# Weighting v for both scan directions as it leaves PSUM, with the forward copy passing through DRAM

**Trace summary.** How to read it: one execution, slowest core, us unless ns; L and a number is a source line. 1 busy time by engine, 2 the same in 40 slices (tenths; PEclk the granted TensorE clock), 3 DMA queues, 4 the chain that set the end, 5 groups by cost and what they waited for, 6 DMA issues and landing times.

```text
span 1223.9 us, 21034 instructions; the slowest of 8 cores (1214.3 to 1223.9 us)
## 1 busy us (share of the span) xinstructions
PE 1036.8 (85%) x6402; PEld 529.7 (43%) x6402; DVE 841.9 (69%) x1968; ACT 613.7 (50%) x1171; POOL 635.4 (52%) x598
## 2 busy tenths in 40 slices
PE   4777869898889999962357777899999999999996
PEld 0244536455554444431245454344444444444442
DVE  0137656777668778768658885588888888745766
ACT  0055544435346566645749998765566556410000
POOL 1456257026006787865815876655555555435454
PEclk9879988999999999985569999999999999999998
DMA  8989975625100010122214874365555654333332
GB/s 228 231 236 225 230 231 182 216 72 189 35 1 27 36 40 31 48 78 85 90 40 149 194 190 136 97 82 74 69 70 76 77 72 52 69 105 104 116 125 86
DMA packets 105518, 137.57 MB, mean 112 GB/s; under 512 B 50240, under 2 KB 58816, under 8 KB 105408
## 3 DMA queue, kind: packets, MB, share of 16 engines
q1 hardware_dynamic: 51792, 112.51, 29.2%
q0 software_dynamic: 51600, 23.06, 16.0%
q10 hardware_dynamic: 2016, 0.67, 0.3%
HBM read 136.20 MB, written 23.07 MB: 130 GB/s over the span
## 4 chain that ended last, share of the span: by engine, by line
PE 60%; DVE 12%; ACT 10%; issue 8%; DMA 6%; POOL 3%; SPq 1%; DVEq 0%; ACTq 0%; POOLq 0%
PE pball L953 24%; PE pball L995 11%; PE pball L778 7%; DMA s_arena<-w_ada 4%; PE pball L695 4%; PE pball L785 3%; PE pball L681 3%; ACT s_arena L1248 3%; DVE s_arena L1465 2%; DVE s_arena L1463 2%; ACT s_arena L1230 1%; ACT s_arena L1210 1%; PE pball L554 1%; DMA s_Sb<-w_ada 1%; POOL s_arena L1906 1%
## 5 line engine op out<-in xcount | busy, mean ns | idle before, releaser
L953 PE MATMUL pball<-s_arena 128*128 128x512 bf16 x1344 | 290.6, 379 | 1.7 <-ACT s_arena L1248 1.7
L953 PEld LDWEIGHTS pball<-s_arena 128*128 128x128 bf16 x1344 | 131.4, 98 | 160.1 <-issue 2.0
L1874 POOL TENSOR_SCALAR s_arena<-s_arena,s_mod 128x512 bf16<-128x512 f32 (+1 forms) x136 | 107.2, 802 | 136.9 <-PE pball L695 70.3
L995 PE MATMUL pball<-s_arena 128*128 128x512 bf16 x672 | 145.4, 379 | 0.0
L1286 ACT ACTIVATE s_xt<-pball,s_fcb,s_fcw 128x512 f32<-128x512 f32 x112 | 86.7, 779 | 72.1 <-PE pball L953 71.3
L1983 POOL TENSOR_TENSOR s_arena<-s_xt 128x512 bf16<-128x512 f32 x56 | 71.3, 1272 | 91.9 <-ACT s_xt L1277 88.5
L778 PE MATMUL pball<-s_arena 128*128 128x512 bf16 x512 | 118.2, 383 | 0.0
L695 PE MATMUL pball<-s_arena 128*128 128x512 bf16 x400 | 114.4, 398 | 0.0
L1785 DVE SCALAR_TENSOR_TENSOR s_xt<-pball,s_fcw,s_xt 128x504 f32<-128x504 f32 x112 | 82.3, 738 | 43.4 <-ACT s_xt L1286 42.5
L681 PE MATMUL pball<-s_arena 128*128 128x512 bf16 (+1 forms) x416 | 108.3, 388 | 0.9 <-DVE s_mod L1525 0.9
L995 PEld LDWEIGHTS pball<-s_arena 128*128 128x128 bf16 x672 | 65.7, 98 | 78.8
(11 more groups left out here) (279 smaller groups left out, 2176.9 us busy)
## 6 DMA issues: line engine op xcount, KB each, us to landing
s_arena<-xoT SPq DMA_DIRECT2D x12, 2048.0 KB, 12.9
s_arena<-w_up POOLq DMA_DIRECT2D x42, 256.0 KB, 5.1
s_arena<-w_ada SPq DMA_DIRECT2D x4, 2048.0 KB, 26.9
s_arena<-w_ada SPq DMA_DIRECT2D x32, 256.0 KB, 7.2
s_arena<-xT SPq DMA_DIRECT2D x4, 2048.0 KB, 11.1
s_xt<-x SPq DMA_DIRECT2D x16, 512.0 KB, 5.4
x1s<-s_arena SPq DMA_DIRECT2D x16, 512.0 KB, 2.9
s_arena<-x1s SPq DMA_DIRECT2D x16, 512.0 KB, 3.6
```

The source lines that it names most:

```text
L953: mm = pe.matmul(PB[2 * ((u + 3) % 4) + w], lhsT=w_up[fc % NWU][:, w, k, :], rhs=h2T[:, k, g * 512:(g + 1) * 512], start=(k == 0), stop=(k ...
L995: mm = pe.matmul(PB[b + hlf], lhsT=gT[fc][:, i * 128:(i + 1) * 128], rhs=w_dn[fc][:, hlf * 512:(hlf + 1) * 512], start=(fc == 0), stop=(fc ...
L1874: ins = pool.tensor_scalar(out=hTs[HB[sl]][:, k, g * W:(g + 1) * W], in0=xin[:, k, :], scalar1=mod[:, 8 + k, vec:vec + 1], scalar2=mod[:, ...
```

**Starting point.**

- median of 3 runs: 1223.96 us (1222.51 to 1225.94)
- the profiled execution: 1225.41 us, span 1223.9 us
- own segment: about 358 to 536 us of the span
- last GpSimd normalisation of the own segment (the chain, L1906): 541.39, lasting 3.14 us
- steps of the chunk states: about 545 to 609 us
- granted clock of TensorE: 1.00 in 460 to 500, 0.54 in 540 to 580, 0.50 in 580 to 630
- busy in 460 to 500: PE 40.00, DVE 30.21, ACT 25.43, POOL 30.59 of 40 us
- busy in 540 to 580: PE 10.99, DVE 29.36, ACT 15.68, POOL 21.01 of 40 us
- forward weighting in the state stage (L1655, DVE): x16, 14.8 us
- backward weighting in the state stage (L1936, POOL): x16, 16.7 us
- scaling of w_out (L1925 and L1927, POOL): x8 each, 8.9 and 18.8 us

**Computes.**

```python
px = einsum('bld,dn->bln', hx, w_in)           # u, v of the gMLP; q, k, v, o and gates of the mLSTM
q, k = split(silu(dwconv3(px_qk)))             # 4 heads of 128
# for each direction, over chunks of 128 tokens:
s   = einsum('bhtd,bhsd->bhts', qc, kc) * w_intra
num = einsum('bhts,bhse->bhte', s, vc) + w_state[..., None] * einsum('bhtd,bhde->bhte', qc, C)
den = s.sum(-1) + w_state * einsum('bhtd,bhd->bht', qc, n)
h   = num / maximum(abs(den), exp(-m_t))[..., None]
C   = w_old * C + einsum('bhs,bhsd,bhse->bhde', w_k, kc, vc)
n   = w_old * n + einsum('bhs,bhsd->bhd', w_k, kc)
# y = head_norm([gmlp_out, h_fwd + h_bwd]) * [1, sigmoid(o)];  z = y @ w_out;  layer norm;  ConvFFN
```

**Modification.** In the own segment ScalarE no longer copies v: it writes a forward-weighted copy with four scaled copies of one head each into one of three small buffers, from which it is stored to a DRAM tensor. VectorE writes the backward-weighted copy from the same bank, after the `ya_stats` of the chunk. The matmuls that take that bank next wait for it. After the segment four loads bring the forward copy back. The weighting in the stage of the chunk states is gone from VectorE and GpSimd. The 129th column of a head is replaced by a bf16 copy of the factors, `GWb`, and a matmul of one column of its own.

```diff
         for pr in range(NT // 2):
+            store_vw(2 * pr)
             store_og(2 * pr)
+            store_vw(2 * pr + 1)
             store_ya(2 * pr)
             store_og(2 * pr + 1)
             store_ya(2 * pr + 1)
...
         sp.wait_ge(s_vps, NSLT + 64)
+        sp.wait_ge(s_kps, NK0 + 32)
+        for b in range(3):
+            sp.wait_ge(s_vwst[b], 16 * len(range(b, NT, 3)))
+        for j in range(4):
+            sp.dma_start(out=ARENA[:, A_KTOK + 2048 * j:A_KTOK + 2048 * (j + 1)].rearrange("p (a n) -> p a n", a=4),
+                         in_=vws_d[4 * j:4 * j + 4].rearrange("a p n -> p a n")).then_inc(s_vwl[j], 16)
...
         def uvo_mm(i, q, c0):
             pe.wait_ge(s_vev, q - 1)
+            pr, o = (q - NSLT) // 8, (q - NSLT) % 8
+            if o == 6:
+                pe.wait_ge(s_vwr, 2 * pr + 1)
+            elif o == 0 and pr:
+                pe.wait_ge(s_vwr, 2 * pr)
...
             for d, c in enumerate((j, NT - 1 - j)):
-                if d:
-                    pe.wait_ge(s_vwr, j + 1)
-                else:
-                    pe.wait_ge(s_vwf, min(2 * j + 1, NT) if j < 8 else NT)
+                if d == 0:
+                    pe.wait_ge(s_vwl[j // 4], 16)
                 for h in range(4):
-                    mm = pe.matmul(PB[...][:, (h % 2) * 256:(h % 2) * 256 + 129], lhsT=ktok[...], rhs=vw[d][:, c, h, :], ...)
+                    mm = pe.matmul(PB[...][:, (h % 2) * 256:(h % 2) * 256 + 128], lhsT=ktok[...], rhs=vw[d][:, c, h, :], ...)
+                    mm = pe.matmul(PB[...][:, (h % 2) * 256 + 128:(h % 2) * 256 + 129], lhsT=ktok[...], rhs=GWb[:, c, 4 * d + h:4 * d + h + 1], ...)
...
-        def v_copy(i, q):
+        def v_forward(i, q):
             act.wait_ge(s_vps, q + 1)
             if i == 0:
-                act.wait_ge(s_mdl, NGO)
-            act.activation(out=vext[:, i, :, 0:128], in_=PB[2 + q % 2].rearrange("p (a b) -> p a b", b=128), func=AF.Copy).then_inc(s_vev, 1)
+                act.wait_ge(s_gm[4], 1)
+                act.wait_ge(s_st, 2 * NG + 2)
+            if i >= 3:
+                act.wait_ge(s_vwst[i % 3], 16 * (i // 3))
+            for h in range(4):
+                ins = act.activation(out=vst[i % 3][:, h, :], in_=PB[2 + q % 2][:, h * 128:(h + 1) * 128], func=AF.Copy, scale=GW[:, 2, i, h:h + 1])
+            ins.then_inc(s_vev, 1)
...
+        def v_backward(i):
+            q = NSLT + 8 * (i // 2) + 4 + 2 * (i % 2)
+            dve.wait_ge(s_vev, q + 1)
...
+            dve.tensor_tensor(out=vbw[:, i, :, :], in0=PB[2 + q % 2].rearrange("p (a b) -> p a b", a=4),
+                              in1=GW[:, 2, i, 4:8].unsqueeze(2).to_broadcast([128, 4, 128]), op=ALU.mult).then_inc(s_vwr, 1)
...
             qk_taps(e0 + 2)
             gate_u(i0)
             ya_stats(i0)
+            v_backward(i0)
             qk_taps(e0 + 3)
             gate_u(i1)
             ya_stats(i1)
+            v_backward(i1)
...
         for j in range(NT - 1):
-            if j < 8:
-                v_weight(j)
-                v_weight(NT - 1 - j)
...
-        for c in range(NT - 1, -1, -1):
-            if c % 2 == 1 and c < 15:
-                if c == 13:
-                    pool.wait_ge(s_bce, 1)
-                w_out_scale((13 - c) // 2)
-            pool.wait_ge(s_vwf, 2 * (NT - 1 - c) + 2 if c >= 8 else NT)
-            pool.tensor_tensor(out=vext[:, c, :, :], in0=vext[:, c, :, :], in1=GW[:, 2, c, 4:8].unsqueeze(2).to_broadcast([128, 4, 129]), op=ALU.mult).then_inc(s_vwr, 1)
+        pool.wait_ge(s_bce, 1)
+        for k in range(7):
+            w_out_scale(k)
```

More of the change, by code:

```diff
@@ L112, in build_nc @@
     og_d = nc.dram_tensor("og_s", [NT, 128, 512], F32).ap()
+    vws_d = nc.dram_tensor("vw_s", [NT, 128, 512], BF16).ap()
     def sb(name, shape, dt=F32):
@@ L160, in build_nc @@
     ktok = ARENA[:, A_KTOK + 16384:A_KTOK + 24576].rearrange("p (a b) -> p a b", a=NT)
-    vext = ARENA[:, A_KTOK + 24576:A_KTOK + 24576 + NT * 4 * 129].rearrange("p (a b c) -> p a b c", a=NT, b=4)
+    vbw = ARENA[:, A_KTOK + 24576:A_KTOK + 24576 + NT * 512].rearrange("p (a b c) -> p a b c", a=NT, b=4)
+    GWb = sb("gwb", [128, NT, 8], BF16)
     PA = ARENA32[:, A_PA // 2:A_PA // 2 + 5136]
@@ L226, in build_nc @@
     SB = ARENA[:, 0:NT * 1032].rearrange("p (c a b) -> p c a b", c=NT, a=8)
-    vw = [ARENA[:, A_KTOK:A_KTOK + NT * 516].rearrange("p (a b c) -> p a b c", a=NT, b=4), vext]
+    vw = [ARENA[:, A_KTOK:A_KTOK + NT * 512].rearrange("p (a b c) -> p a b c", a=NT, b=4), vbw]
+    vst = [ARENA[:, A_PA + 8224 + i * 512:A_PA + 8736 + i * 512].rearrange("p (a b) -> p a b", a=4) for i in range(3)]
     w_out = ARENA[:, 16512:24704].rearrange("p (k n) -> p k n", k=8)
@@ L335, in build_nc @@
     s_oin = sem("own_edge_and_gate_matmuls")
-    s_vwf = sem("v_weighted_forward")
+    s_vwst = [sem("v_forward_%d_stored" % i) for i in range(3)]
+    s_vwl = [sem("v_forward_%d_landed" % i) for i in range(4)]
     s_vwr = sem("v_weighted_backward")
@@ L442, in store_og, with store_vw @@
             sp.dma_start(out=og_d[i], in_=og_t[i % 2]).then_inc(s_ogst[i % 2], 16)
+        def store_vw(i):
+            sp.wait_ge(s_vev, NSLT + 8 * (i // 2) + 5 + 2 * (i % 2))
+            sp.dma_start(out=vws_d[i], in_=vst[i % 3].rearrange("p a b -> p (a b)")).then_inc(s_vwst[i % 3], 16)
         for pr in range(NT // 2):
+            store_vw(2 * pr)
             store_og(2 * pr)
+            store_vw(2 * pr + 1)
             store_ya(2 * pr)
@@ L853, in kv_mm @@
             for d, c in enumerate((j, NT - 1 - j)):
-                if d:
-                    pe.wait_ge(s_vwr, j + 1)
-                else:
-                    pe.wait_ge(s_vwf, min(2 * j + 1, NT) if j < 8 else NT)
+                if d == 0:
+                    pe.wait_ge(s_vwl[j // 4], 16)
                 for h in range(4):
-                    mm = pe.matmul(PB[4 * (j % 2) + 2 * d + h // 2][:, (h % 2) * 256:(h % 2) * 256 + 129], lhsT=ktok[:, c, h * 128:(h + 1) * 128], rhs=vw[d][:, c, h, :], start=True, stop=True)
+                    mm = pe.matmul(PB[4 * (j % 2) + 2 * d + h // 2][:, (h % 2) * 256:(h % 2) * 256 + 128], lhsT=ktok[:, c, h * 128:(h + 1) * 128], rhs=vw[d][:, c, h, :], start=True, stop=True)
+                    mm = pe.matmul(PB[4 * (j % 2) + 2 * d + h // 2][:, (h % 2) * 256 + 128:(h % 2) * 256 + 129], lhsT=ktok[:, c, h * 128:(h + 1) * 128], rhs=GWb[:, c, 4 * d + h:4 * d + h + 1], start=True, stop=True)
                 mm.then_inc(s_kv, 1)
@@ L864, in pe_prog @@
         pe.wait_ge(s_vev, NSLT + 64)
+        pe.wait_ge(s_vwr, NT)
         pe.wait_ge(s_kta, NK0 + 32)
@@ L889, in num_den @@
                 pe.wait_ge(s_Sb, NT)
-                pe.wait_ge(s_vwr, NT)
             for d in range(2):
@@ L893, in num_den @@
                     n = d * 4 + h
-                    pe.matmul(PB[5 + d][:, h * 128:(h + 1) * 128], lhsT=Pm[c % 2][d][:, h, :], rhs=vw[d][:, c, h, 0:128], start=True, stop=False)
+                    pe.matmul(PB[5 + d][:, h * 128:(h + 1) * 128], lhsT=Pm[c % 2][d][:, h, :], rhs=vw[d][:, c, h, :], start=True, stop=False)
                     pe.matmul(PB[5 + d][:, h * 128:(h + 1) * 128], lhsT=qkT[:, h, cs], rhs=SB[:, c, n, 0:128], start=False, stop=True)
-                    pe.matmul(PB[7][:, n:n + 1], lhsT=Pm[c % 2][d][:, h, :], rhs=vw[d][:, c, h, 128:129], start=True, stop=False)
+                    pe.matmul(PB[7][:, n:n + 1], lhsT=Pm[c % 2][d][:, h, :], rhs=GWb[:, c, n:n + 1], start=True, stop=False)
                     mm = pe.matmul(PB[7][:, n:n + 1], lhsT=qkT[:, h, cs], rhs=SB[:, c, n, 128:129], start=False, stop=True)
@@ L1039, in own_exps @@
             act.activation(out=GW[:, 2, :, :], in_=li, func=AF.Exp)
+            act.activation(out=GWb[:], in_=li, func=AF.Exp)
             act.activation(out=GW[:, 1, :, :], in_=bb, func=AF.Exp, bias=LN_KSCALE)
@@ L1173, in act_prog @@
             qk_center(e0 + 2)
-            v_copy(i0, q0 + 4)
+            v_forward(i0, q0 + 4)
             qk_silu(e0 + 1)
@@ L1180, in act_prog @@
             qk_silu(e0 + 2)
-            v_copy(i1, q0 + 6)
+            v_forward(i1, q0 + 6)
             og_tanh(i1, q0 + 7)
@@ L1605, in gate_u @@
             ins.then_inc(s_ya, 1)
+        def v_backward(i):
+            q = NSLT + 8 * (i // 2) + 4 + 2 * (i % 2)
+            dve.wait_ge(s_vev, q + 1)
+            if i == 0:
+                dve.wait_ge(s_mdl, NGO)
+                dve.wait_ge(s_gm[4], 1)
+            dve.tensor_tensor(out=vbw[:, i, :, :], in0=PB[2 + q % 2].rearrange("p (a b) -> p a b", a=4),
+                              in1=GW[:, 2, i, 4:8].unsqueeze(2).to_broadcast([128, 4, 128]), op=ALU.mult).then_inc(s_vwr, 1)
         def ya_stats(i):
@@ L1651, in diag_rows @@
             ins.then_inc(s_diag, 1)
-        def v_weight(c):
-            dve.tensor_tensor(out=vw[0][:, c, :, :], in0=vext[:, c, :, :], in1=GW[:, 2, c, 0:4].unsqueeze(2).to_broadcast([128, 4, 129]), op=ALU.mult).then_inc(s_vwf, 1)
         def state_step(j):
@@ L1670, in dve_prog @@
```

(3 more changed lines are left out.)

**Outcome.** The edit hardly moved the run time (-0.47%).

The kernel takes 1220.6 us after the change against 1225.98 us before, both the median of 18 runs. The ratio is 0.9953, with a 95% interval of 0.9941 to 0.9965, that is 5.7 us faster. The forecast was 1225 us within 1215 to 1235 us, as a change of nearly nothing with slower likelier than faster.

The account below looks back on a forecast made before the run. The prediction took TensorE to bound the own segment and hand-overs between engines the state stage. Its +14.5 us and -13.2 us summed to +1.3 us, for a forecast of 1225 us within 1215 to 1235 us.

Parts of the forecast that it names:

- +14.5 us: Own segment: total growth claimed, from TensorE's waits of 13 us, ScalarE's copies 0.5 us and a further wait of 1 us.
- The 4.1 us of pair 0: Own segment, pair 0: TensorE stands about 4.1 us until VectorE's product behind the even chunk's ya statistics is done.
- The 1.8 us of the even pairs: Own segment, sized on pair 6: TensorE stands about 1.8 us for VectorE's product, counted three times.
- the 1.2 us of the odd pairs: Own segment, odd pairs: 0.45 us of transposes lie between, so TensorE stands 1.2 us, counted three times.
- 13 us was forecast: Own segment, pairs 0 to 6: TensorE's waits for VectorE's product, 4.1 + 3 x 1.8 + 3 x 1.2 us.
- the steps were to gain 15.7 us: State stage, steps 1 to 14: from 54 us to 38.5 us at 2.75 us a step, given as -15.7 us.
- the stage 13.2 us: State stage, net: -15.7 us of the steps, less about 2.5 us for a later step 1, giving -13.2 us.
- forecast sum of +1.3 us: Whole kernel: +14.5 us in the own segment and -13.2 us in the state stage.
- The opening of the state stage: Start of the state stage: step 1 begins about 2.5 us later, behind the forward v's load from DRAM.
- 0.5 us on the path: Own segment: ScalarE's four small copies in place of one add 0.5 us.
- second wait in each pair: Own segment: the next pair's wait on the odd chunk, perhaps 1 us in all.
- two terms of like size: Own segment's growth of +14.5 us against the state stage's gain of -13.2 us.

**Why the prediction was wrong.**

**The cause of the measured outcome.** The change costs 13.2 us in the own segment (177.9 to 191.1 us) and gives 18.7 us in the stage of the chunk states (75.0 to 56.3 us), in means of the eight cores. The sum, -5.5 us, is about the measured gain (ratio 0.9953, interval 0.9941 to 0.9965, or -5.7 us). The cost is TensorE waiting for its PSUM bank until VectorE's backward product is done; the gain is the weightings that are gone from the steps, less a load from DRAM ahead of them. Each half was shown by a run of its own. With the backward product moved ahead of the other VectorE work of its chunk, and everything else as in the change, the own segment was back to 179.3 us. With both weightings left out of the kernel before, the state stage fell to 53.2 us and the kernel's time by 1.85%. With the loads of the change issued ahead of the last three stores, its state stage fell from 56.3 to 51.8 us.

**The own segment: right mechanism, size nearly right, in part by luck.** The prediction said that TensorE would have to wait for a bank until VectorE had finished the chunk's statistics and then the product, and that all of it would be on the path, +14.5 us. From TensorE's first product of the segment to the end of GpSimd's last normalisation on core 7 it was +12.6 us (186.2 to 198.8). The 4.1 us of pair 0 measured 4.04 us. The 1.8 us of the even pairs was 1.24 us, the 1.2 us of the odd pairs 0.8 us. Pairs 0 to 6 sum to 10.1 us, where 13 us was forecast, and pair 7, which the forecast left out, adds 1.1 us. The forecast also left out TensorE's clock, and that made up for most of the difference. Behind the 4 us wait in pair 0, the granted clock of core 7 was 0.50 of full speed in 374 to 377 us, that is 1.2 GHz, and sixteen products took 6.00 us in place of 3.6: 2.4 us more. On core 0, whose wait was 3.89 us, the clock stayed at 1.00 (381 to 385 us) and they took 3.61 us; on core 3 behind the same 3.89 us they took 6.30 us. Core 0 is the exception: its own segment is the shortest of the eight, 188.6 us, where the other seven have 191.0 to 191.7. The Trainium skill, "TensorE: Matmul & The Clock Gate", section "Why this matters for your kernels", says that idle gaps between bursts of matmuls put the engine back to its slower clock; by that rule the gap costs more than itself, and the trace agrees on seven cores and not on core 0. In the run with the product moved forward one wait of 1.8 to 2.0 us was left, and the sixteen products behind it took 3.61 us on cores 0, 1, 6 and 7 and 5.30 us on cores 2 to 5.

**The state stage: the step that failed.** The prediction took every step for eight casts, 2.5 us, plus a whole hand-over of 0.25 us, 2.75 us, and so 38.5 us for fourteen; the steps were to gain 15.7 us and the stage 13.2 us. The term that was mis-sized is this step: it measured 2.47 us. The casts and hand-overs don't follow each other in every step. There are two copies of the state, and while ScalarE casts one, VectorE updates the other, so two steps together take one group of casts, one group of updates and one hand-over each way: 2.46 + 0.23 + 2.17 + 0.09 = 4.95 us in the chain of core 7. From the first update of step 1 to the last of step 14 core 7 took 54.5 us before (549.81 to 604.36) and takes 34.2 us (560.51 to 594.74): -20.3 us in place of -15.7. With six casts a step in place of eight, the same sum fell below VectorE's own pace, 2.16 us of work and 0.17 us between the groups, and a step took 2.33 us. The error of 4.6 us in this term is by itself enough to turn the forecast sum of +1.3 us negative.

**The opening of the state stage: right.** The prediction said that the first load of the forward copy, issued behind the last stores, would delay step 1 by 2.5 us. From the end of GpSimd's last normalisation to step 1 it was 12.6 us against 9.6 us, +3.0 us. With the loads issued ahead of the last three stores it was 7.7 us, and the state stage 51.8 us: the detour through DRAM costs 4.9 us there, part of which is hidden in the comparison with before, where two weightings stood in the opening.

**The small terms.** ScalarE's four scaled copies of v took 1.14 us a chunk against 0.60 us for the one copy, +0.54 us of ScalarE's time; the forecast had 0.5 us on the path in all, and no run shows that part alone. The Trainium skill, "VectorE: DVE Perf Modes", section "The TRN2 errata — SBUF-src ops pay a fixed extra latency per instruction", has a cost per ScalarE instruction from PSUM of 172 cycles and one per element at 1.2 GHz, which gives, as an estimate, 0.57 us for one copy of 512 columns and 1.0 us for four of 128; the trace agrees within 0.15 us. The forecast's second wait in each pair, 1 us in all, did not occur on core 7: its eight waits are one in each pair.

**What the range and the chances missed.** The time, 1220.6 us, lies in the range, but the chance was placed wrong: 0.38 on slower and 0.25 on faster, for two terms of like size that were each known to a few microseconds. On core 7 the cost was put 1.9 us too high, the gain of the steps 4.6 us too low and the opening 0.5 us too low, so that +1.3 us became -4.7 us (12.6 - 17.3); the two large errors went the same way.

**What stays open.** The last 1.4 us between the run with the product moved forward and the segment before (179.3 against 177.9 us) stand beside the one wait left, in pair 0, and its clock: the segment is 178.4 to 179.0 us on the four cores whose products kept their 3.61 us, and 179.7 to 180.1 us on the other four. No run took that wait away. Nor was the new order of the w_out scalings tried alone. Why the first stage, ahead of the own segment, differs by up to 13.6 us from core to core wasn't tried.

**What to carry to other kernels.**

When a value gets a second reader of its PSUM bank, put that read ahead of all other work of its engine that isn't needed sooner: with the same 0.7 us product a chunk the segment grew by 13.2 us behind the statistics, and by 1.4 us in front of them. When two engines pass a double-buffered state to and fro, count two steps as one string of work of each engine plus a hand-over each way, compare it with two strings of either engine alone, and take the longest. Here that was 4.95 us for two steps and not 5.5; with two casts fewer, VectorE alone set it, 2.33 us a step. And look for short pauses in the chain, since a view that joins pieces can hide them. Where an added wait of several microseconds falls in a stretch that TensorE sets, add to the upper end of its price the products behind it at half clock.

**What the runs showed of the hardware.**

A wait of 3.9 to 4.0 us in a stretch that was otherwise busy halved the granted clock of TensorE for a while on seven of eight cores, and one of 3.89 us on core 0 did not. Shorter waits can do it too: behind 2.0 us, with the product moved forward, four cores took 5.30 us for sixteen products, and core 6, behind a wait of the same 2.00 us, 3.61 us. So the length of the wait alone doesn't tell. The windows of core 7 of the kernel after (window, its length, the busy time of PE, PEld, DVE, ACT and POOL, the granted clock, the DMA share, GB/s):

```profile
366.00:374.00 8.00, 4.00 (x22) 1.83 (x20) 7.48 (x27) 4.83 (x10) 4.07 (x5) 0.88 0.14 51
374.00:377.00 3.00, 2.95 (x8) 1.03 (x9) 2.69 (x8) 0.00 (x0) 2.76 (x4) 0.50 0.00 0
377.00:380.00 3.00, 3.00 (x11) 1.21 (x10) 1.79 (x9) 1.14 (x4) 1.20 (x2) 0.68 0.08 27
380.00:388.00 8.00, 8.00 (x45) 3.88 (x43) 3.40 (x13) 5.16 (x8) 6.28 (x8) 1.00 0.15 55
```

The clock was still 0.50 when the wait had ended and TensorE was busy again, and was back at 1.00 by 380 us.

A VectorE group that must wait for VectorE's own previous group starts 0.17 us after it, and ScalarE's casts of 129 columns, 0.39 us each alone, follow each other every 0.29 us within a pair of groups (4.80 us for sixteen).
